# Page slots, a fourth side bank and the order of the start in a decoder step

**Profiler page.** How to read it: one execution, slowest core, us unless ns; L and a number is a source line. 1 busy time by engine, 2 the same in 40 slices (tenths; PEclk the granted TensorE clock), 3 DMA queues, 4 the chain that set the end, 5 groups by cost and what they waited for, 6 DMA issues and landing times.

```text
span 2242.4 us, 42077 instructions
## 1 busy us (share of the span) xinstructions
PE 2201.1 (98%) x17100; PEld 2152.5 (96%) x17100; DVE 1184.0 (53%) x1494; ACT 825.8 (37%) x803; POOL 186.1 (8%) x246
## 2 busy tenths in 40 slices
PE   8999999999999999999999999999999999999998
PEld 8999999999999999988887889999999999999998
DVE  6555445454445557556535666555444554445554
ACT  5333233333333344345444445433323333233333
POOL 1510000000000031100000632000000000000022
PEclk9999999999999999999999999999999999999999
DMA  8765566656665567666976666666556665666553
GB/s 234 160 170 161 159 168 169 165 151 171 167 166 155 156 155 206 185 190 179 288 215 178 188 186 186 174 166 166 159 162 169 164 164 158 169 163 165 154 156 100
DMA packets 696453, 386.55 MB, mean 172 GB/s; under 512 B 18280, under 2 KB 677900, under 8 KB 695768
## 3 DMA queue, kind: packets, MB, share of 16 engines
q1 hardware_dynamic: 683464, 363.32, 59.4%
q10 hardware_dynamic: 8768, 15.77, 2.2%
q0 software_dynamic: 4112, 5.94, 1.2%
HBM read 373.86 MB, written 11.13 MB: 172 GB/s over the span
## 4 chain that ended last, share of the span: by engine, by line
PE 89%; DVE 3%; DMA 2%; ACT 2%; issue 2%; SPq 1%; POOL 0%; ACTq 0%; DVEq 0%; POOLq 0%
PE bank L895 29%; PE bank L897 28%; PE bank L896 28%; DMA vpages<-cache_v 2%; PE bank L958 1%; DVE wlo L1755 1%; SPq L392 1%; SPq L393 1%; PE bank L1150 1%; ACT whi L1352 1%; PE bank L1096 0%; PE bank L1012 0%; PE bank L833 0%; ACT ps L1468 0%; DVE ynat L2332 0%
## 5 line engine op out<-in xcount | busy, mean ns | idle before, releaser
L895 PE MATMUL bank<-xn_hi,whi 128*128 128x288 f32 x3536 | 1053.8, 298 | 8.6 <-DVE xn_lo L1745 3.4
L896 PE MATMUL bank<-xn_hi,wlo 128*128 128x288 f32 x3536 | 1045.2, 296 | 0.0
L897 PE MATMUL bank<-xn_lo,whi 128*128 128x288 f32 x3536 | 1041.8, 295 | 0.0
L1755 DVE TENSOR_TENSOR wlo<-wraw,whi 128x2048 fp32r<-128x2048 f32 (+3 forms) x335 | 716.0, 2137 | 403.8 <-ACT whi L1352 403.3
L1352 ACT CAST whi<-wraw 128x2048 fp32r<-128x2048 f32 (+3 forms) x335 | 594.1, 1773 | 755.4 <-PE bank L897 746.7
L895 PEld LDWEIGHTS bank<-xn_hi,whi 128*128 128x128 f32 x3536 | 664.8, 188 | 17.2 <-issue 11.8
L897 PEld LDWEIGHTS bank<-xn_lo,whi 128*128 128x128 f32 x3536 | 667.9, 189 | 0.0
L896 PEld LDWEIGHTS bank<-xn_hi,wlo 128*128 128x128 f32 x3536 | 666.1, 188 | 0.1
L895 PE MATMUL bank<-h_hi,whi 128*128 128x288 f32 x1376 | 410.9, 299 | 0.0
L896 PE MATMUL bank<-h_hi,wlo 128*128 128x288 f32 x1376 | 408.8, 297 | 0.0
L897 PE MATMUL bank<-h_lo,whi 128*128 128x288 f32 x1376 | 406.8, 296 | 0.0
(11 more groups left out here) (378 smaller groups left out, 1173.9 us busy)
## 6 DMA issues: line engine op xcount, KB each, us to landing
wraw<-ffn_w_gate SPq DMA_DIRECT2D x85, 1024.0 KB, 6.0
wraw<-ffn_w_up SPq DMA_DIRECT2D x85, 1024.0 KB, 5.9
wraw<-ffn_w_down SPq DMA_DIRECT2D x64, 960.0 KB, 5.7
wraw<-w_in SPq DMA_DIRECT2D x40, 1024.0 KB, 6.3
wraw<-ffn_w_down SPq DMA_DIRECT2D x32, 832.0 KB, 5.3
vpages<-cache_v SPq DMA_DIRECT2D x64, 256.0 KB, 4.0
wraw<-w_out SPq DMA_DIRECT2D x64, 256.0 KB, 3.5
kpage<-cache_k ACTq DMA_DIRECT2D x60, 256.0 KB, 4.0
```

The costliest lines, as they stand in the source:

```text
L895: pe.matmul(out, hi, rhs_hi, start=nth == 0, stop=False)
L896: pe.matmul(out, lo, rhs_hi, start=False, stop=False)
L897: return pe.matmul(out, hi, rhs_lo, start=False, stop=nth == nk - 1)
L1755: dve.tensor_tensor(tile_ap(wlo, s, nk), tile_ap(wraw, (base + j) % LOADS, nk), tile_ap(whi, s, nk).bitcast(F32), ALU.subtract).then_inc(s ...
```

**Old kernel.**

- median of 3 runs: 2241.28 us (2239.4 to 2245.78)
- the profiled execution: 2243.55 us
- its span, first to last instruction: 2242.4 us
- mean granted TensorE clock: 0.995
- PE busy: 98% of the span
- DVE, ACT, POOL busy: 53%, 37%, 8%

**Reference program.**

```
x = x + 0.5 * swiglu(rmsnorm(x))                     # 2048 -> 5504 -> 2048
x = x + [attention | state space | gated recurrence](rmsnorm(x) @ w_in) @ w_out
x = x + 0.5 * swiglu(rmsnorm(x))
y = rmsnorm(x)
```

```
pk = cache_k[page_table]; pv = cache_v[page_table]
s_past = q . pk * scale + decay;  s_new = q . k * scale + decay, masked
pr = softmax(concat(s_past, s_new))
out = pr_past @ pv + pr_new @ v
```

**Modification.** The start: SP asks for block 0, block 1, the sample and then the half tiles; PE turns block 0, block 1, the gains, the sample, with block 1 in banks 6, 7, 0 and 1, the gains in bank 3 and the sample in bank 2; its filler uses `ones` twice and so starts on the first constant. On ACT the sample's square moves behind block 1's, and block 1's copies ahead of the first half tile's cast. On DVE the first half tile's low part comes behind all copies.

Side banks: from the job ("x", 0, 0) on there are four, the fourth being bank 4, and a job takes the one that was used longest ago.

Pages: the third and fourth key page of step 0 go to value slots 2 and 3, and the wait for the stores moves to the third page of step 1. There are 12 value slots: the eight of before, the values' halves of the two prompt blocks in `kvn`, the sample keys' part of `kvn`, and `spare`, which lies over `sq`. Half 0 takes eight of them (0 to 3 and 8 to 11), half 1 all. A page takes a slot that was never used or the one used longest ago. The four pages of a step count on one semaphore, and PE waits for it once.

```diff
-    X_BANK = (bank[1:5], bank[6:8] + bank[1:3])
+    X_BANK = (bank[1:5], bank[6:8] + bank[0:2])
...
+    SIDE, side_jobs, side_last = {}, [0, 0, 0, 0], [-4, -3, -2, -1]
+    for name, j in JOB.items():
+        banks = range(3 if j < JOB["x", 0, 0] else 4)
+        r = min(banks, key=lambda q: side_last[q])
+        SIDE[name] = r, side_jobs[r]
+        side_jobs[r], side_last[r] = side_jobs[r] + 1, j
...
-    def key_slot(r):
-        return kts[:, r, :] if r < 2 else kvn[:, r - 2, 0:512]
+    def key_slot(n, r):
+        if r < 2:
+            return kts[:, r, :]
+        return kvn[:, r - 2, 0:512] if n else vpages[:, r, :]
+
+    def value_home(slot):
+        if slot < 2 * VRING:
+            return vpages[:, slot, :]
+        return kvn[:, slot - 2 * VRING, 512:] if slot < 10 else kvn[:, 2, 0:512] if slot == 10 else spare[:]
+
+    value_last, VALUE = {}, []
+    for u in range(8 * PAGES):
+        young = [s for s in range(12) if s not in value_last and (s < VRING or s >= 2 * VRING or u >= 36)]
+        slot = young[0] if young else min(value_last, key=value_last.get)
+        VALUE.append((slot, value_last.get(slot)))
+        value_last[slot] = u
...
     def side(*name):
-        return bank[5 + JOB[name] % 3]
+        r = SIDE[name][0]
+        return bank[5 + r if r < 3 else 4]
     def claim(pe, *name):
-        j = JOB[name]
-        if j >= 3:
-            pe.wait_ge(sem(f"side_read{j % 3}"), j // 3)
+        r, before = SIDE[name]
+        if before:
+            pe.wait_ge(sem(f"side_read{r}"), before)
...
+        load_x(0)
+        load_x(1)
         sp.dma_start(xnat[0:NS, 2, :], I["x_sample"].rearrange("b t d -> (b t) d")).then_inc(sem("x_loaded2"), 16)
-        load_x(0)
         load_half(0, 0)
-        load_x(1)
         load_half(0, 1)
         sp.wait_ge(sem("x_loaded1"), 16)
...
                 def value_page_free(u):
-                    w = u - 32
-                    if 4 <= w < 8:
+                    slot, before = VALUE[u]
+                    if before is not None:
+                        sp.wait_ge(sem("vpage_used"), before + 1)
+                    elif slot < VRING:
+                        sp.wait_ge(sem("kts_used"), 1)
+                    elif VRING <= slot < 2 * VRING:
                         sp.wait_ge(sem("scores_read"), 2)
-                    elif w >= 8:
-                        sp.wait_ge(sem("vpage_used"), u - 2 * VRING + 1)
-                    elif u >= VRING:
-                        sp.wait_ge(sem("vpage_used"), u - VRING + 1)
+                    elif slot >= 2 * VRING:
+                        sp.wait_ge(sem("kv_stored"), 16 * 7)
+                        take(sp, "pv", H_ATT // 2 - 1)
...
     def _(pe):
-                pe.matmul(bank[5][:, 256:384], ones[:], ident[:], start=True, stop=True)
-        keep_clock(9)
-        pe.wait_ge(sem("x_loaded2"), 16)
-        for k in range(KT):
-            m = pe.transpose(bank[0][:, k * NS:(k + 1) * NS], xnat[0:NS, 2, k * P:(k + 1) * P], ident[0:NS, 0:NS])
-        m.then_inc(sem("x_turned"), 1)
+                pe.matmul(bank[5][:, 256:384], ones[:], ones[:], start=True, stop=True)
+        pe.wait_ge(sem("const_ready"), 1)
+        keep_clock(11)
         for b in range(2):
...
-                keep_clock(1)
+                if kg % 2:
+                    keep_clock(1)
...
+        pe.wait_ge(sem("x_loaded2"), 16)
+        pe.wait_ge(sem("x_kept2"), 1)
+        for k in range(KT):
+            m = pe.transpose(bank[2][:, k * NS:(k + 1) * NS], xnat[0:NS, 2, k * P:(k + 1) * P], ident[0:NS, 0:NS])
+        m.then_inc(sem("x_turned"), 1)
+        keep_clock(4)
...
+                    pe.wait_ge(sem(f"cache_v_loaded{i % 3}"), 64 * (i // 3 + 1))
                     for r in range(4):
-                        slot, loads = value_slot(4 * i + r)
-                        pe.wait_ge(sem(f"cache_v_loaded{slot}"), 16 * loads)
...
     def _(act):
-                        if u == 2:
+                        if u == 6:
                             act.wait_ge(sem("kv_stored"), 16 * 7)
-                        act.copy(key_slot(u % 4), src[:, :]).then_inc(side_read("kt", u), 1)
+                        act.copy(key_slot(i, u % 4), src[:, :]).then_inc(side_read("kt", u), 1)
...
-                row_square(2)
                 keep_x(0)
                 row_square(0)
+                keep_x(1)
                 hi_part(0, 0)
-                keep_x(1)
...
                 hi_part(3, 0)
                 row_square(1)
+                row_square(2)
                 hi_part(2, 1)
...
     def _(dve):
-        dve.wait_ge(sem("x_turned"), 1)
-        dve.tensor_copy(xT[:, :, NP_:], bank[0][:, :].rearrange("p (k t) -> p k t", k=KT)).then_inc(sem("x_kept"), 1)
-        keep_x(0)
+        for b in range(2):
+            keep_x(b)
         dve.wait_ge(sem("gains_turned"), 1)
-        dve.tensor_copy(gains[:].rearrange("p n k -> p (n k)"), bank[0][:, 0:64]).then_inc(sem("gains_kept"), 1)
+        dve.tensor_copy(gains[:].rearrange("p n k -> p (n k)"), bank[3][:, 0:64]).then_inc(sem("gains_kept"), 1)
+        dve.wait_ge(sem("x_turned"), 9)
+        dve.tensor_copy(xT[:, :, NP_:], bank[2][:, :].rearrange("p (k t) -> p k t", k=KT)).then_inc(sem("x_kept"), 1)
...
                 lo_part(0, 0)
-                keep_x(1)
```

More of the change, by code:

```diff
@@ L219, in build @@
     ynat = fin("ynat", [P, 3, D])
+    spare = over("sq", "spare", [P, 512])
     bank = [ctx.enter_context(nc.psum_tensor(f"bank{i}", [P, 512], F32)) for i in range(8)]
-    X_BANK = (bank[1:5], bank[6:8] + bank[1:3])
+    X_BANK = (bank[1:5], bank[6:8] + bank[0:2])
     STAT = 7
@@ L364, in side, with load_page @@
     def side(*name):
[L365 removed]
+        r = SIDE[name][0]
+        return bank[5 + r if r < 3 else 4]
     def claim(pe, *name):
[L369 to L371 removed]
+        r, before = SIDE[name]
+        if before:
+            pe.wait_ge(sem(f"side_read{r}"), before)
         return side(*name)
     def side_done(*name):
[L375 removed]
+        return sem(f"side_done{SIDE[name][0]}")
     def side_read(*name):
[L378 removed]
+        return sem(f"side_read{SIDE[name][0]}")
     def take(eng, *name):
[L382 removed]
+        eng.wait_ge(side_done(*name), SIDE[name][1] + 1)
         return side(*name)
     def copied(eng, *name):
[L387 to L389 removed]
+        eng.wait_ge(side_read(*name), SIDE[name][1] + 1)
+    def load_page(eng, page_to, slot, name, u):
         at = page_of(u)
         page = eng.value_load(pid[0:1, at:at + 1], min_val=0, max_val=POOLP - 1)
[L393 removed]
+        eng.dma_start(page_to, I[name][0].rearrange("n s h d -> (n s) (h d)")[bass.ds(page * PAGE, PAGE), :])\
             .then_inc(sem(f"{name}_loaded{slot}"), 16)
@@ L843, in _ @@
                     pe.wait_ge(sem(f"x_loaded{b}"), 16)
-                if b and kg == 2:
-                    pe.wait_ge(sem("x_kept"), 2)
                 if b and kg == 3:
-                    pe.wait_ge(sem("x_kept2"), 1)
+                    pe.wait_ge(sem("x_kept"), 1)
                 for k in range(4):
@@ L1012, in key_scores @@
                         m = pe.matmul(bank[2 + pg // 4][32 * r:32 * r + 32, pg % 4 * P:(pg % 4 + 1) * P], qblk[:, r, p, :],
-                                      key_slot(r)[:, p * P:(p + 1) * P], start=p == 0, stop=p == 3)
+                                      key_slot(n, r)[:, p * P:(p + 1) * P], start=p == 0, stop=p == 3)
                 m.then_inc(sem("kts_used"), 1)
@@ L1144, in mix_tensor @@
                         copied(pe, "pt", i // PAGES, 2)
+                    pe.wait_ge(sem(f"cache_v_loaded{i % 3}"), 64 * (i // 3 + 1))
                     for r in range(4):
-                        slot, loads = value_slot(4 * i + r)
-                        pe.wait_ge(sem(f"cache_v_loaded{slot}"), 16 * loads)
-                    for r in range(4):
-                        slot, loads = value_slot(4 * i + r)
                         pe.matmul(bank[4][32 * r:32 * r + 32, :], pts[:, pg * P + 32 * r:pg * P + 32 * r + 32],
-                                  vpages[:, slot, :], start=pg == 0, stop=False).then_inc(sem("vpage_used"), 1)
+                                  value_home(VALUE[4 * i + r][0]), start=pg == 0, stop=False).then_inc(sem("vpage_used"), 1)
                     if pg == PAGES - 1:
@@ L1361, in hi_half @@
             act.copy(half_of(whi, i % 2, 1 - late), half_of(wraw, i % LOADS, late))\
-                .then_inc(sem("hi_done" if late else "hi_half"), 1)
+                .then_inc(sem("hi_done" if late else "hi_early"), 1)
         def row_square(b):
@@ L1368, in row_square @@
             act.wait_ge(sem(f"x_loaded{b}"), 16)
-            if b == 0:
-                act.wait_ge(sem("squared"), SQ_INC[2])
+            if b == 2:
+                act.wait_ge(sem("squared"), SQ_INC[0])
             act.activation(ynat[0:rows, b % 2, :], xnat[0:rows, b, :], ACT.Square,
@@ L1768, in lo_half @@
             else:
-                dve.wait_ge(sem("hi_half"), j + 1)
```

(3 more changed lines are left out.)

30 lines of the change are left out of this document (11 added, 19 removed).

**Outcome.** The changed kernel takes 2222.16 us (median of 4 runs, 2221.4 to 2226.34) against 2243.53 us for the kernel before beside it (4 runs, 2239.4 to 2252.7): a ratio of 0.99, with a 95% interval of 0.9873 to 0.9927. The forecast was 2225.8 us in a range of 2218 to 2234. The profiled executions stand at 2222.87 and 2243.55 us, 20.7 us apart, where the sum said 15.5.

What follows compares the result with a forecast made beforehand. TensorE was taken as the bound, busy 2201.1 of 2242.4 us; terms 1.6 + 3.5 + 3.0 + 3.9 + 3.5 = 15.5 us off the median of 2241.3 gave 2225.8 us, range 2218 to 2234.

Steps and rivals of the forecast that it cites:

- the engines as the bound: Rival, values of half 0: DMA engines stay the bound, 0.5 us gained in place of 3.0, ending at 2228.3; chance 0.14.
- program order that gives the waits back: Rival: ACT's and DVE's program order returns the waits, 9.2 us gained in all, ending at 2232.1; chance 0.14.
- a start and a middle that aren't reached: Rival: both rivals above plus a start gaining only 0.3; 5.4 us gained, ending at 2235.9; chance 0.09.
- late key pages: Rival, half 0: value loads running ahead compete with key pages, landings near 10 us, kernel slower at 2248; chance 0.02.
- Start: Kernel start: reordered loads, turns and copies bring the first product sooner; 1.6 us, bounds 0.3 and 3.5.
- the faster of the two cases of the sum: Start: with block 0's transposes at the fast clock, first product at 15.8 us; at the slow clock 17.7.
- From there ACT is the chain: Start, after block 0 is turned: ScalarE's copies, table load, square and cast set the pace, 6.0 us.
- Key step 0: Key step 0: third key copy waits for no store, two idles and a half-rate stretch go; 3.5 us, bounds 1.0 and 3.9.
- Half 0: Values of batch half 0: eight slots let loads be asked for a step sooner; 3.0 us, bounds 0 and 3.9.
- Half 1: Values of half 1: twelve slots remove two page waits and a half-rate stretch; 3.9 us, bounds 1.5 and 4.8.
- Fourth bank: From the turning of x on: claims wait for the reader of four jobs ago; 3.5 us, bounds 0 and 6.5.
- The remark on 1246.70: Last input tile: the 1.25 us idle on DVE's take stays; the claim ahead comes free but is waited away there.

Runs made afterwards that it cites:

- early_table: The changed kernel with one more single-element ScalarE activation ahead of the first copies, to pull the table load earlier; 2225.04 us (one run).
- bank_alone: The kernel before with the fourth side bank alone; 2239.1 us, ratio 0.9987.
- more_bytes: The changed kernel with 442 KB of further, unread loads in each of six steps of the values of half 0; 2224.75 us (one run).
- three_banks: The changed kernel without the fourth side bank; 2227.89 us (one run).
- early_take: The changed kernel with VectorE's take of the last input tile ahead of the two decay steps, right behind the merge; 2222.38 us, ratio to before 0.9912.
- other_order: The changed kernel with that take, output tile 1's rounding and low part, and the sample's square moved in program order; 2220.46 us, ratio to before 0.9906.
- long_filler: The changed kernel with eight filler multiplies in place of four ahead of the first product; 2222.43 us, ratio to before 0.9913.

**Why the prediction was right, and where it was off.**

**The frame held.** The gain lies in the five stretches that were named and nowhere else, and in each the wait that was named went; what came in place of the last ones is told under the fourth bank. The rivals that end at less (the engines as the bound, program order that gives the waits back, a start and a middle that aren't reached, late key pages) did not decide; key pages cost TensorE one wait of 0.17 us.

**Start (1.6; 1.2 on the mean).** The size came out near by luck: errors of both signs cancel. The first product came at 15.3, half a us ahead of the faster of the two cases of the sum (15.8), and ahead of the 16 to 18 that were named as a sign of being right. But the square of the sample, costed at 0 and at most 0.5, is not covered: TensorE waits 0.79 us at the root spread of the changed kernel, and with the square moved into ScalarE's idle time that wait is gone and the way to the root took 0.82 us less. And the execution that the sum was made against was one with a late clock; two of the three others with the old start reach the root spread 1.5 to 1.8 us earlier. "From there ACT is the chain" was wrong for the new order, as early_table shows. It did not hold in the kernel before either: ScalarE worked without a pause up to 16.0, but then idled 1.52 us for VectorE's copy ahead of its first rounding.

```profile
17.54 1.81 ACT L1401 ACTIVATE xn_hi<-xT,gains 128x288 fp32r<-128x288 f32 x4 [1.52 <-DVE xT L1696]
```

**Key step 0 (3.5; 3.5 to 4.7, 4.3 on the mean).** Right as told: copy, low part, scores, clock. By the profiled execution it is 3.6. The wait for the stores differs by a us between executions whose instructions up to there are the same (3.41 before, 4.48 in bank_alone), and the profiled one had the shorter wait. Why it differs is not shown.

**Half 0 (3.0; 3.4 on the mean).** The mechanism was right, a release that comes a step too late. The term was mis-sized by the step "at the 298 GB/s of the full engines it takes 10.56": the engines had room, more_bytes shows 356 GB/s in a step of the same length. The prediction's sentence on the figure of the Trainium skill (DMA: Bandwidth & Descriptors, Specifications), which put the whole 3.9 in place of 3.0, was nearer by the profiled execution (3.7), but not by the mean (3.4).

**Half 1 (3.9; 6.2 on the mean).** The largest miss. Against the profiled execution alone it is 5.4: the 0.9 us that VectorE's low part was to give back measured 0.22 (row at 1188.07), and 0.6 are the fourth bank's, in the turning of `x`, where the sum had nothing for it. Without these 0.6 the slots are worth 4.8 by the profiled execution and 5.9 on the mean. The low part starts 28.8 us behind the first gate in both kernels, as the sum took it; TensorE's own arrival was put 0.7 us too early (its tile starts at 1201.39 in the kernel before; 4.1 less is 1197.3, not 1196.6). The rest is that the wait itself varies: without the part, the stretch took 56.4 to 61.5 us in four executions, and the profiled one, at 57.7, was among the shorter; bank_alone, whose instructions are the same up to the turning of `x`, had taken 4.5 us more than it by then. With it, every execution with twelve slots took 52.3 to 52.9.

**Fourth bank (3.5; 3.6 on the mean, 4.2 with the turning of `x`; 5.0 in this stretch by the profiled execution).** Right for the waits that were named: three_banks brings each back with the same reader. The remark on 1246.70 was right as well, that what is freed ahead of the last input tile is waited away there: the two idles became one of 2.78 us, and early_take and other_order show GpSimd's and VectorE's order behind it. At the last unit the rival on ACT's and DVE's order came true. Two claims waited there in the kernel before, 0.69 and 1.26 us, which the sum did not list. With the fourth bank the first is down to 0.12 and the second is gone, but TensorE then waits one step later, where it uses the turned states themselves, for ScalarE's copy of them: 1.78 us. So of 1.95 us 1.90 are still there (before, then the changed kernel):

```profile
1309.65 0.50 PE L1236 MATMUL bank<-bexp,xw 128*128 128x512 f32 x1 [0.69 <-DVE grs L2200]
1312.36 0.50 PE L1236 MATMUL bank<-bexp,xw 128*128 128x512 f32 x1 [1.26 <-ACT h0t L1565]
```
```profile
1291.95 0.65 PE L1257 MATMUL bank<-h0t,cpad 128*32 128x128 f32 x8 [1.78 <-ACT h0t L1582]
```

A half-rate stretch of 3.41 us begins there, which the kernel before doesn't have. So one of the prediction's signs of being wrong, new half-rate stretches, did come, here and at the first products. There it cost nothing (long_filler); what the one at the last unit costs was not run.

**The sum.** 15.5 was made from one execution; by the means over executions the same parts are worth 18.7 us, and by the medians 21.4 against the 4 runs and 19.7 against the 27 runs of before (2241.86 - 2222.16). Of the 3.2 us between sum and means, 2.3 are half 1 (with what the bank does there), 0.8 the key step, 0.4 half 0 and 0.1 the bank; the start takes 0.4 off. Two means lie beyond the upper bounds that the prediction gave them: the key step (4.3, bound 3.9) and the slots of half 1 (5.9, bound 4.8). The forecast held because all bounds together left room for that. The four kernels with one part each gain 1.0, 4.7, 8.5 and 2.8 us by their medians, 16.9 in all.

**What to carry to other kernels.**

Waits on buffers that are released just too late differed here from one execution to the next (half 1 took 56.4 to 61.5 us), while the same stretch with enough slots was nearly the same in all (52.3 to 52.9): a sum made from one profile prices such a wait at that execution's luck, so give the stretch a range. Whether DMA engines are full is told by asking them for more, not by a busy share near 1. And idle time that ends in a neighbour's program order can come back one wait further on, as at the first output tile and at the last unit; whether shortening the slowest neighbour's own chain would end that, no run here shows.

**What the runs showed of the hardware.**

The same start, instruction for instruction, ran with the clock rising at 6.4 us (bank_alone) or at 10.3 (before), 1.8 us apart at the first product. A half-rate stretch lasted 3.41 us in nearly all rows (6.83 in a few), but for the one that the end of each span cuts off; and where ScalarE and VectorE set the pace, at the first products, it cost nothing (21.84 us with it, 21.83 without). ScalarE's table load stood ahead of the first copy, not ahead of the first activation with a function, took 1.28 us, and the copy began 0.01 us behind it; the drain that the Trainium skill (ScalarE: Activation LUTs, What ACT_TABLE_LOAD costs) adds to a switch is in none of these rows.
